# First choice's slot tables spread over ScalarE and GpSimd, and two projections moved behind the tables

## What was changed

For the first choice (k = 0) VectorE now makes only the one-hot of blocks, into `first_owners`. ScalarE makes the one-hot of places as relu(1 - (place - slot)^2), and GpSimd makes the two products with row numbers and weights. On TensorE, `ple_project(4)`, which stood between the two sets of table products, comes after both, ahead of `ple_project(5)`, and ten idle products go.

```diff
@@ -201,6 +201,7 @@
         oh = take(NT * NBLK)
         cmp16 = take(NOVF)
         eb = take(NOVF * NE)
+        first_owners = eb[:, 0:NT * NBLK]
         assert top[0] <= TAIL
         top[0] = TAIL
         iota = take(P)
@@ -977,6 +978,17 @@
                                              in_=y, in_offset=None, bounds_check=2 * TOKENS - 1,
                                              oob_is_err=False).then_inc(signal, 16)
 
+            def by_tile(v, n):
+                return v.rearrange("p (t n) -> p t n", n=n)
+
+            def each(v, n):
+                return v.unsqueeze(2).broadcast_to([P, NT, n])
+
+            pool.wait_ge(s_rta, 5)
+            first_table = V[0].rearrange("p (t c v) -> p t c v", t=NT, c=2)
+            for c, column in enumerate((idk[0], wk[0])):
+                nc.gpsimd.tensor_tensor(first_table[:, :, c, :], by_tile(first_owners, NBLK), each(column, NBLK), ALU.mult).then_inc(s_const, 1)
+
             for e in range(2):
                 pool.wait_ge(s_idxg, e + 1)
                 gather(e, s_g[e])
@@ -1324,9 +1336,15 @@
                     act.wait_ge(s_idx, indexed)
                 nc.scalar.activation(y[:, 0:C], bank(5), ACT.Copy, scale=w_cur[b]).then_inc(s_y0, 1)
 
-            for i in range(2, NQ):
-                if i + 2 < NQ:
-                    p_turned(i + 2)
+            p_turned(4)
+            projected(2)
+            act.wait_ge(s_rta, 5)
+            for t in range(NT):
+                ins = nc.scalar.activation(Ph[0][:, t * P:(t + 1) * P], iota, ACT.Square, bias=sk[0][:, t:t + 1], scale=-1.0)
+            link(act, "act", ins)
+            nc.scalar.activation(Ph[0], Ph[0], ACT.Relu, bias=ones[:, 0:1], scale=-1.0).then_inc(s_rta, 1)
+            p_turned(5)
+            for i in range(3, NQ):
                 projected(i)
             slots_hi(0, 1)
             slots_hi(1, 2)
@@ -1818,6 +1836,10 @@
                 chain(tt(stk[k], stk[k], bk[k], ALU.add))
                 chain(nc.vector.scalar_tensor_tensor(vk[k], pk[k], float(P), stk[k], ALU.is_ge, ALU.mult))
                 chain(tt(vk[k], vk[k], ek[k], ALU.add))
+                if k == 0:
+                    chain(tt(r3(first_owners, NBLK), rowof(iota[:, 0:NBLK], NT), over(vk[0], NBLK), ALU.is_equal))
+                    dve.sem_inc(s_rta, 1)
+                    continue
                 chain(tt(r3(Ph[k], P), rowof(iota, NT), over(sk[k], P), ALU.is_equal))
                 chain(tt(r3(oh, NBLK), rowof(iota[:, 0:NBLK], NT), over(vk[k], NBLK), ALU.is_equal))
                 Vv = V[k].rearrange("p (t c v) -> p t c v", t=NT, c=2)
@@ -2336,9 +2358,11 @@
             ple_project(3)
             p_transpose(5)
             for k in range(2):
-                if k == 1:
-                    ple_project(4)
-                pe.wait_ge(s_rt, 3 + k)
+                if k == 0:
+                    pe.wait_ge(s_rta, 6)
+                    pe.wait_ge(s_const, 9)
+                else:
+                    pe.wait_ge(s_rt, 3)
                 for t in range(NT):
                     last = nc.tensor.matmul(bank(2, 2 * NBLK), Ph[k][:, t * P:(t + 1) * P], V[k][:, t * 2 * NBLK:(t + 1) * 2 * NBLK],
                                             start=(k == 0 and t == 0), stop=(k == 1 and t == NT - 1))
@@ -2382,10 +2406,10 @@
                 pe.wait_ge(s_hl, e + 1)
                 strided_transposes(0, th, 4, KE).then_inc(s_mht, 1)
 
+            ple_project(4)
             ple_project(5)
             pe.wait_ge(s_tab, 1)
             pe.wait_ge(s_convs, 1 + 2 * (NQ - 1))
-            idle_products(7, 10)
             slots_turned(0, 16, None)
             idle_products(7, 9)
             pe.wait_ge(s_xsl, 1)
```

## What the kernel has to compute

```python
def moe_ffn(h, idx, wts, w_g, w_u, w_d):      # idx, wts: (N, 2), first and second choice
    ...
    slot_tok = jnp.full((S,), N, jnp.int32).at[dest].set(st)     # token of each slot
    slot_w = jnp.zeros((S,), sw.dtype).at[dest].set(sw)          # its weight
    ...
    xs = h_pad[slot_tok].reshape(n_blocks, MOE_BLOCK, D)
    ...
    def expert_block(args):
        xb, e = args
        return (jax.nn.silu(xb @ w_g[e]) * (xb @ w_u[e])) @ w_d[e]

def finish_layer(x, p, o_attn, c, lp):
    ...
    x = x + moe_ffn(h, idx, wts, ...)
    gate = jax.nn.sigmoid(rms_norm(x, lp['g_ple']) @ lp['w_ple_gate'])
    return x + gate * (p @ lp['w_ple_proj'])                     # p @ w_ple_proj: the ple projection
```

## The kernel as it stood

| what | value |
|---|---|
| time, median of 3 runs | 1252.72 us (1251.61 to 1253.76) |
| profiled execution, its own time / its span | 1255.38 us / 1253.2 us |
| TensorE busy from 500 to 522 / 522 to 535 / 535 to 560 / 560 to 1120 us | 18.48 / 11.26 / 22.79 / 560.00 us |
| granted TensorE clock from 535 to 560 us / from 560 to 1120 us | 0.93 / 1.00 |
| DMA share from 522 to 535 / 560 to 1120 us | 0.52 / 0.99 |
| second table on VectorE ends; TensorE's products with it | 522.06 us; 522.11 to 524.36 us |
| first gather: GpSimd starts it; the first transposes of its rows on TensorE | 526.43 us; 531.32 us |
| high part of these rows on ScalarE | 532.51 to 533.53 us |
| two GpSimd operations of 128x256 float32 in the mixer | 0.62 and 1.19 us |
| a ScalarE pass of 128x128 / of 128x2048 float32 | 0.31 / 1.92 us |
| ScalarE's copy of one projection (two passes of 128x512) | 1.08 us |
| GpSimd between 492.12 and 526.43 us | idle |

### Profiler output for the unedited kernel

The page is one execution under the profiler, slowest core; times in us unless marked ns, Lnnn a source line. Parts: engine busy times, 40 slices in busy tenths (PEclk is TensorE's granted clock), DMA queues, the critical chain, the costliest instruction groups (busy, mean ns, idle before and its releaser), DMA issues.

```text
span 1253.2 us, 18084 instructions
## 1 busy us (share of the span) xinstructions
PE 1210.0 (97%) x6276; PEld 1010.6 (81%) x6276; DVE 925.3 (74%) x953; ACT 705.2 (56%) x866; POOL 405.0 (32%) x397
## 2 busy tenths in 40 slices
PE   6999998999999999899999999999999999999998
PEld 5888987788778888578888888888888888876886
DVE  4122876677793325789999999999999999987452
ACT  5221415555662213357778777777778777765221
POOL 2110007655150000124454445543554345432000
PEclk9999999999999999999999999999999999999999
DMA  7985301101353211489999999999999999985521
GB/s 258 275 246 157 87 35 68 68 34 41 95 213 115 84 60 63 143 314 387 381 373 376 387 365 366 382 381 378 386 394 391 402 398 398 381 332 202 168 97 54
DMA packets 81409, 305.01 MB, mean 243 GB/s; under 512 B 32306, under 2 KB 35074, under 8 KB 53584
## 3 DMA queue, kind: packets, MB, share of 16 engines
q1 hardware_dynamic: 71136, 286.50, 62.2%
q0 software_dynamic: 10224, 17.85, 3.8%
HBM read 281.70 MB, written 42.13 MB: 258 GB/s over the span
## 4 chain that ended last, share of the span: by engine, by line
PE 54%; DVE 3%; DMA 1%; ACT 1%; issue 1%; SPq 0%; DVEq 0%; ACTq 0%; POOLq 0%
PE ps L491 17%; PE ps L489 17%; PE ps L490 17%; PE ps L1982 3%; DMA mem<-in_p_prompt 1%; PE ps L1989 1%; ACT whl L1371 0%; DMA mem<-h_rows,mem 0%; DVE whl L454 0%; DVE mem L1821 0%; PE ps L2343 0%; ACT whl L1268 0%; DVE mem L1813 0%; DVE whl L457 0%; DVE mem L1812 0%
## 5 line engine op out<-in xcount | busy, mean ns | idle before, releaser
L454 DVE TENSOR_TENSOR whl<-mem,whl 128x2048 fp32r<-128x2048 f32 x203 | 464.2, 2288 | 28.8 <-ACT whl L1268 21.3
L489 PE MATMUL ps<-whl,ahl 128*128 128x512 f32 x1136 | 449.6, 396 | 7.2 <-DVE ahl L454 6.0
L491 PE MATMUL ps<-whl,ahl 128*128 128x512 f32 x1136 | 437.8, 385 | 0.0
L490 PE MATMUL ps<-whl,ahl 128*128 128x512 f32 x1136 | 437.2, 385 | 0.0
L1268 ACT ACTIVATE whl<-mem 128x2048 fp32r<-128x2048 f32 x198 | 379.8, 1919 | 96.3 <-PE ps L491 96.3
L489 PEld LDWEIGHTS ps<-whl,ahl 128*128 128x128 f32 x1136 | 215.2, 189 | 49.8 <-DVE whl L457 6.8
L491 PEld LDWEIGHTS ps<-whl,ahl 128*128 128x128 f32 x1136 | 214.3, 189 | 43.5
L490 PEld LDWEIGHTS ps<-whl,ahl 128*128 128x128 f32 x1136 | 215.0, 189 | 39.1
L976 POOL DMA_INDIRECT y_rows<-mem x35 | 92.6, 2645 | 293.7 <-DVE mem L1861 292.8
L1052 ACT ACTIVATE mem<-mem 128x1024 bf16<-128x1024 f32 (+1 forms) x45 | 39.6, 881 | 151.1 <-DVE mem L1770 97.4
L971 POOL DMA_INDIRECT mem<-h_rows,mem x36 | 101.1, 2809 | 66.2 <-DVE mem L1835 34.3
(11 more groups left out here) (241 smaller groups left out, 1307.1 us busy)
## 6 DMA issues: line engine op xcount, KB each, us to landing
mem<-in_w_e_gate SPq DMA_DIRECT2D x66, 1024.0 KB, 7.5
mem<-in_w_e_up SPq DMA_DIRECT2D x66, 1024.0 KB, 7.5
mem<-in_w_e_down SPq DMA_DIRECT2D x66, 1024.0 KB, 7.7
x_parts<-ahl SPq DMA_DIRECT2D x9, 1024.0 KB, 6.3
ahl<-x_parts SPq DMA_DIRECT2D x9, 1024.0 KB, 4.9
mem<-in_x_prompt SPq DMA_DIRECT2D x16, 512.0 KB, 4.1
mem<-y_rows SPq DMA_DIRECT2D x14, 512.0 KB, 5.7
mem<-in_w_in SPq DMA_DIRECT2D x4, 1024.0 KB, 11.2
```

What stands on the lines that cost most here:

```text
L454: return which.tensor_tensor(out, full, hi.bitcast(F32), ALU.subtract)
L489: nc.tensor.matmul(out, act_hi, whl[:, 0, w_at], start=first, stop=False)
L490: nc.tensor.matmul(out, act_hi, whl[:, 1, w_at], start=False, stop=False)
L491: return nc.tensor.matmul(out, act_lo, whl[:, 0, w_at], start=False, stop=last)
```

## A guess before measuring

The prediction took the table-to-gather hand-over chain before the first expert product (534.85 us) to set the end. Of about 2.55 us off VectorE, 1.4 us was to reach that product, giving 1251.3 us, between 1249.5 and 1253.2 us.

## Timing with the edit

Change in run time: +0.34%.

The changed kernel takes 1256.81 us (median of 9 executions, 1255.96 to 1260.29) beside 1253.05 us before (median of 9, 1251.47 to 1254.29): 1.0034 times as long, 95% interval 1.0024 to 1.0045. It is slower, where a slightly shorter time was forecast. The traced execution of the changed kernel took 1256.73 us with a span of 1254.9 us; that of before took 1255.38 us, longer than any of that kernel's nine timed executions, so the two traces differ by less than the medians.

A forecast was written before the change was run, and what follows sets the result against it.

The forecast's parts named there:

- the term for the store: Before the first rows' split, ScalarE's last projection copy waits for the previous projection's store: 2.7 us, plus 1.08 us of copying.
- the end of the forecast stretch: Split of the first gathered rows on ScalarE, forecast to begin near 530.5 to 531.5 us, where it began at 532.5.
- the forecast gain of 1.4 us: First expert product on TensorE, forecast 0.9 to 2 us sooner than 534.85 us; 1.4 us was taken.
- The slower end that the prediction named: Store meets gathers and weight chunk, clock falls further without idle products: about 1255.5 us; slower by over 0.2%, chance 0.08.
- The one-hot of places on ScalarE (the owners): Nine small squares and one pass of 1152 on ScalarE, an estimated 3 us, beginning near 513 us.
- the end of the stretch that the prediction allowed: ScalarE's owners and GpSimd's products done by 517 us, before the second table, then at about 519.4 us.
- a lower clock only where the ten idle products were taken out: TensorE's granted clock, 0.93 from 535 to 560 us before, could fall further without the ten idle products.
- 2.55 us off VectorE: First choice's 128x1152 comparison and two 128x432 products leave VectorE, so second table products begin near 519.6 instead of 522.11 us.
- the estimate of 1.1 to 2 us: Each of the first choice's two products moved to GpSimd, estimated from its 128x256 operations.
- The two projections behind the tables: On TensorE, 2 x 3.5 us from 521.8 us puts the gathered rows' turning near 528.9 us, where it was 531.3.
- a shift of the first product does pass to the end: TensorE is busy without a break from 560 to 1120 us, so a shift of the first expert product reaches the end.

## Looking back

### Why the prediction was wrong

**The main cause.** The change is slower because the first expert product waits for a store. (Times "after the comparison" count from the start of VectorE's comparison for the first choice, since whole traces shift by up to 2.4 us.) The fifth ple projection, moved behind the tables, is copied by ScalarE only at 527.17 us (521.36 us before); its store takes 5.54 us; the copy of the sixth projection needs the same buffer and waits for it; and the high part of the first gathered rows (their split) stands behind that copy in ScalarE's order. With that high part put ahead of the copy, and nothing else altered, the kernel took 1253.93 instead of 1256.81 us, as long as before (ratio 0.9996, interval 0.9986 to 1.0006), and the first product came 20.69 instead of 24.22 us after the comparison. Of these 3.53 us, 0.37 us were won by faster table products ahead of the split, so the wait for the store is worth about 3.2 us.

**The step that failed** is the term for the store. The prediction let ScalarE copy the sixth projection after a store of 2.7 us and so put the split of the first gathered rows "near 530.5 to 531.5 us". The mechanism was named rightly, its size was not. The 2.7 us were the median of five stores, none of which ran beside a gather. The DMA issues of before from 500 to 540 us also hold a store that was not alone: the sixth projection's, of half the size, issued at 534.00 us beside weight loads and a gather.

```profile
ple_rows<-mem SPq DMA_DIRECT2D x1, 256.0 KB, 5.8
```

In the changed kernel the fifth projection's store is issued at 528.28 us, behind gathers issued at 525.75 and 527.36 us, and takes 5.54 us. On the time scale of the kernel before (0.73 us earlier) its data were ready 0.9 us later than forecast (527.5 instead of 526.6 us) and ScalarE could go on only 5.65 us after that, so the split began at 534.15 us, 2.65 us past the end of the forecast stretch. The first product came at 536.49 us on that scale, about 3.0 us later than the 533.45 us that the forecast gain of 1.4 us meant; the time missed its forecast by 5.5 us (1256.81 against 1251.3 us), so the store does not account for all of the miss. The Trainium skill, on the page "DMA: Bandwidth & Descriptors", section "Queues, rings and completion order", says that each DMA engine takes turns between the queues that have work for it, a packet at a time; the long store beside the gathers fits that, but no run here shows the turns themselves. The slower end that the prediction named, a store that meets the gathers and the weight chunk, is what came, at a stated chance of 0.08; it should have had far more. Of its two causes for the store only the gathers count: with the weight chunk held back the store still took 5.3 us, and beside the chunk without a gather 3.0 us.

**The one-hot of places on ScalarE (the owners), an estimated 3 us,** took 4.0 us (2.74 for nine squares, 1.25 for the last pass) and came at 517.73 us, which on the scale of before is 517.0 us, the end of the stretch that the prediction allowed. What it left out is TensorE: that engine stood still for 1.25 us until they came, its granted clock was 0.83 from 515 to 525 us, and the 36 table products took 5.89 us instead of 4.46. The prediction looked for a lower clock only where the ten idle products were taken out; from 535 to 560 us it was 0.93, as before. In the changed kernel the slow clock is the smaller cost: the second table was ready only at 520.99 us, and in the run with the split ahead of the copy, whose products ran at full speed, the first gather went out 0.37 us sooner after the comparison. With seven idle products ahead of the tables the two sets of products took 2.15 and 2.25 us and the time was 1255.96 instead of 1256.81 us, a difference not clear of noise. A product of 512 columns took 0.43 us from start to start at the lower level and 0.23 us at the higher one in the first expert; the Trainium skill, page "TensorE: Matmul & The Clock Gate", section "Wait — 56ns, not 53.3ns?", gives 426.7 ns for the lower level, and the trace agrees.

**2.55 us off VectorE** became 1.80 us. One 128x288 product with both operands in SBUF took 1.10 us instead of 0.46 while GpSimd made its two products; the one just before it, with an operand in PSUM, kept its 0.46 us. The Trainium skill, page "SBUF — State Buffer", section "SBUF: two separate sides", says that VectorE operations with two SBUF inputs and GpSimd operations that read SBUF share a pair of ports, which one holds for a whole instruction while the other waits; the trace agrees, with 0.64 us more for that product. Another 0.15 us is VectorE's wait for its own one-hot of blocks before it signals the other engines.

**What was right.** GpSimd's two products took 0.89 us each, a little under the estimate of 1.1 to 2 us. The two projections behind the tables (only the fifth was moved there, the sixth stood there already) do fill the time until the gathered rows have landed: the turning starts 1.44 us sooner, of 2.4 us forecast. And a shift of the first product does pass to the end: in eight traces it came 20.69 to 27.50 us after the comparison, and what follows it took 716.4 to 718.5 us.

**The halves of the change.** The order alone, with all table work on VectorE, took 1260.87 us (ratio 1.0059): TensorE stood still for 4.24 us before the second choice's table products, ran them at a clock of 0.66, and the store held up the split by 5.3 us. The engines alone, with the fifth projection left between the table products, took 1256.16 us (ratio 1.0023): no store in the way, but owners that come later than VectorE's did, and products at the lower clock (4.15 instead of 2.21 us for the first set). Each half loses by itself. Together they lose less than the order alone; the second table, done 1.80 us sooner, fits that.

**What stays open.** In the traces the change delays the first product by 1.64 us against one trace of before and 1.85 us against a second, yet the medians differ by 3.76 us. Both traced executions of before (1255.38 and 1255.18 us) were some 2 us above that kernel's median, which accounts for the difference in number. In the run with the split ahead of the copy the first product came 1.7 to 1.9 us sooner than in these two traces, and yet its median was no shorter than before. The granted clock goes with this gap: in the trace of the changed kernel read in stretches of 5 us up to 1250 us, it lay below 0.97 in four places (near 140, 335, 520 and 555 us), in each trace of before in two. Of the 33 executions of before that were timed beside the experiments, the 13 with a mean clock of 0.999 or 1.000 took 1252.8 us on average, the 16 with 0.996 or 0.997 took 1254.4 us; both traced ones had 0.997. The changed kernel's nine executions had 0.991 to 0.996. So the clock may hold much of the rest of the loss, but no run here changed the clock alone, and that is not shown.

### What to carry to other kernels

When work is moved along one engine, follow its result through every buffer and queue to the next user, and look at what stands behind that user in the same engine's order: here a copy of no urgency stood in front of the one that the next stage waits for, and its buffer had a single slot. Take the duration of a transfer from rows in which the same neighbours are in flight as there will be after the change, not from the median of quiet ones. Work between two dependent steps of TensorE may be there to keep it busy; when it is taken away, price the steps at both levels of the clock.

### What the runs showed of the hardware that had not been expected

A 512 KB store landed in 2.6 to 2.9 us with no weight load and no gather beside it (four stores before 520 us), in 3.0 us beside a 1 MB weight load, and in 5.2 to 5.6 us when GpSimd's gathers of rows had been issued just ahead of it. The DMA engines need not be full for that: with the weight chunk held back they were half busy (a share of 0.50, 177 GB/s) from 528.3 to 533.6 us, while the store took 5.3 us. And 1.25 us in which TensorE stood still, after a stretch of short pauses, was followed by a granted clock of 0.83 over ten microseconds in the changed kernel, while a pause of 1.18 us at the same place in the run with the split ahead of the copy left it at 1.00: the two sets of table products took 2.25 us each there. Whether such a pause costs clock differed between these executions.
